# Attention values of two heads by 64-column matmuls into one PSUM bank, their denominators into the other

### What does this kernel compute?

```python
h = rmsnorm(x, g_pre); proj = h @ w_in               # x: (32, 2048, 1024)
val, gate = proj[..., :1024], proj[..., 1024:]
y_pool = pool_mixer(val[..., :384])                  # causal window means, linear map
y_ssm  = s5_mixer(val[..., 384:768])                 # complex diagonal scan, GELU, GLU
y_att  = memory_attention(val[..., 768:], mem)       # 4 heads of 64, 256 memory tokens
out = (concat(y_pool, y_ssm, y_att) * silu(gate)) @ w_out
x = x + rmsnorm(out, g_post)
```

### What was edited?

`Vv` now holds V alone: 256 columns for each half of the tokens. A tile of 64 columns of ones stands beside it. `values` issues eight matmuls of 64 columns of weights instead of four of 128: for each half of the tokens, the values of the two heads into partitions 0 to 63 and 64 to 127 of the first bank of `pX`, and then, with the ones as weights, the denominators into the same partitions of the second bank. So values and denominators of a head stand in the same partitions, and `den_inverse` takes one logarithm over 128 partitions, `att_scale` is one multiplication over 128 partitions, and `V_copy` is one cast. The wait for the ones moves from VectorE's first `V_copy` to TensorE's `values` of quarter 0 of tile 0. The semaphores' counts follow (`den` two per quarter instead of three, `ya` one instead of two, `V_cp` one per batch instead of four); the waits on them elsewhere keep their places, as in the lines of `state_in` and `y_out`.

```diff
-        Vv = sb("Vv", 8 * 128, BF16)
+        Vv = sb("Vv", 2 * 256, BF16)
+        ones = sb("ones", 64, BF16)
...
             def den_inverse(n, u):
                 e.wait_ge(pvmm.sem, pvmm.at(n, u))
                 if u > 0:
-                    e.wait_ge(ya.sem, ya.at(n, u - 1, 1))
-                e.activation(out=ld.v(np_=64), in_=pX.v([[1, 512]], p0=64, np_=64), func=AF.Ln).then_inc(den.sem, 1)
-                e.activation(out=ld.v(p0=64, np_=64), in_=pX.v([[1, 512]], off=512, np_=64),
-                             func=AF.Ln).then_inc(den.sem, 1)
-                e.wait_ge(den.sem, den.at(n, u, 1))
+                    e.wait_ge(ya.sem, ya.at(n, u - 1))
+                e.activation(out=ld.v(), in_=pX.v([[1, 512]], off=512), func=AF.Ln).then_inc(den.sem, 1)
+                e.wait_ge(den.sem, den.at(n, u, 0))
                 e.activation(out=ld.v(), in_=ld.v(), func=AF.Exp, scale=-1.0).then_inc(den.sem, 1)
...
             def att_scale(n, u):
                 a, half = divmod(u, 2)
-                e.wait_ge(den.sem, den.at(n, u, 2))
+                e.wait_ge(den.sem, den.at(n, u, 1))
...
-                for hh in range(2):
-                    e.tensor_tensor(out=yaT.v([[1, 512]], off=1024 * a + 512 * half, p0=64 * hh, np_=64),
-                                    in0=pX.v([[1, 512]], off=512 * hh, p0=64 * hh, np_=64),
-                                    in1=ld.v(p0=64 * hh, np_=64), op=ALU.mult).then_inc(ya.sem, 1)
+                e.tensor_tensor(out=yaT.v([[1, 512]], off=1024 * a + 512 * half), in0=pX.v([[1, 512]]), in1=ld.v(),
+                                op=ALU.mult).then_inc(ya.sem, 1)
...
             def V_copy(b):
                 e.wait_ge(kvmm.sem, kvmm.at(b, 1))
-                for hh in range(2):
-                    for mc in range(2):
-                        e.tensor_copy(out=Vv.v([[512, 2], [1, 64]], off=(2 * hh + mc) * 128 + 64 * hh),
-                                      in_=pX.v([[128, 2], [1, 64]], off=512 + 256 * mc + 64 * hh)).then_inc(V_cp.sem, 1)
+                e.tensor_copy(out=Vv.v(), in_=pX.v([[1, 512]], off=512)).then_inc(V_cp.sem, 1)
...
-            e.wait_ge(Vones.sem, 1)
             V_copy(0)
...
-            e.memset(Vv.v(), 1.0).then_inc(Vones.sem, 1)
+            e.memset(ones.v(), 1.0).then_inc(Vones.sem, 1)
...
                 elif u > 0:
-                    e.wait_ge(ya.sem, ya.at(n, u - 1, 1))
-                for hh in range(2):
-                    for mc in range(2):
-                        ins = e.matmul(pX.v([[1, 512]], off=512 * hh),
-                                       lhsT=Vv.v([[1, 128]], off=((2 * a + hh) * 2 + mc) * 128),
-                                       rhs=PT.v([[1, 512]], off=(mc * 2 + hh) * 512), start=mc == 0, stop=mc == 1)
+                    e.wait_ge(ya.sem, ya.at(n, u - 1))
+                else:
+                    e.wait_ge(Vones.sem, 1)
+                for mc in range(2):
+                    for part in range(2):
+                        for hh in range(2):
+                            w = ones.v() if part else Vv.v([[1, 64]], off=mc * 256 + a * 128 + 64 * hh)
+                            ins = e.matmul(pX.v([[1, 512]], off=512 * part, p0=64 * hh, np_=64), lhsT=w,
+                                           rhs=PT.v([[1, 512]], off=(mc * 2 + hh) * 512), start=mc == 0,
+                                           stop=mc == 1)
                 ins.then_inc(pvmm.sem, 1)
```

More of the change, by code:

```diff
@@ L245, in build_nc @@
         kT_cp = sig("kT_copied", range(NB))
-        V_cp = sig("V_copied", [(b, k) for b in range(NB) for k in range(4)])
+        V_cp = sig("V_copied", range(NB))
         umm = sig("u_matmul", [(n, j) for n in tn for j in range(8)])
@@ L278, in build_nc @@
         pvmm = sig("pv_matmul", [(n, u) for n in tn for u in U])
-        den = sig("den_inverse", [(n, u, k) for n in tn for u in U for k in range(3)])
-        ya = sig("att_scaled", [(n, u, h) for n in tn for u in U for h in range(2)])
+        den = sig("den_inverse", [(n, u, k) for n in tn for u in U for k in range(2)])
+        ya = sig("att_scaled", [(n, u) for n in tn for u in U])
         att_g = sig("att_gated", [(n, a) for n in tn for a in range(2)])
@@ L1077, in att_gate @@
                 e.wait_ge(gate.sem, gate.at(n, GATES.index(6 + a)))
-                e.wait_ge(ya.sem, ya.at(n, 3, 1))
+                e.wait_ge(ya.sem, ya.at(n, 3))
                 e.tensor_tensor(out=Gt.v([[1, 1024]], off=(6 + a) * 1024), in0=yaT.v([[1, 1024]], off=1024 * a),
@@ L1257, in glu @@
                         e.wait_ge(kT_cp.sem, kT_cp.at(tiles[n + 1][0]))
-                        e.wait_ge(V_cp.sem, V_cp.at(tiles[n + 1][0], 3))
+                        e.wait_ge(V_cp.sem, V_cp.at(tiles[n + 1][0]))
                 else:
@@ L1303, in state_in @@
                 elif c == 1 and n > 0:
-                    e.wait_ge(ya.sem, ya.at(n, 1, 1))
+                    e.wait_ge(ya.sem, ya.at(n, 1))
                 elif c == 1:
@@ L1307, in state_in @@
                 elif n == 0:
-                    e.wait_ge(ya.sem, ya.at(0, 3, 1))
+                    e.wait_ge(ya.sem, ya.at(0, 3))
                 else:
@@ L1370, in scores @@
                         e.wait_ge(kT_cp.sem, kT_cp.at(tiles[n][0]))
-                        e.wait_ge(V_cp.sem, V_cp.at(tiles[n][0], 3))
+                        e.wait_ge(V_cp.sem, V_cp.at(tiles[n][0]))
                 else:
```

### What does the profiler show before the change?

How to read it: one execution, slowest core, us unless ns; L and a number is a source line. 1 busy time by engine, 2 the same in 40 slices (tenths; PEclk the granted TensorE clock), 3 DMA queues, 4 the chain that set the end, 5 groups by cost and what they waited for, 6 DMA issues and landing times.

```text
span 1261.0 us, 18387 instructions; the slowest of 8 cores (1256.9 to 1261.0 us)
## 1 busy us (share of the span) xinstructions
PE 1001.9 (79%) x6056; PEld 499.3 (40%) x6056; DVE 791.4 (63%) x995; ACT 634.2 (50%) x850; POOL 409.2 (32%) x535
## 2 busy tenths in 40 slices
PE   2366859797989879878889788987898889979772
PEld 2344414443454334533454244433453344424331
DVE  4566539656855678467954786467855596477521
ACT  4433368564365545555565536553655437543421
POOL 3730104413252216322542226221632235221331
PEclk9568779898999999999999999998999899998997
DMA  7452500226330570147031642066123722162037
GB/s 216 145 134 68 86 0 1 84 51 161 107 101 18 136 182 30 56 90 192 37 117 27 158 135 81 4 153 165 34 85 79 164 76 84 37 162 70 0 81 187
DMA packets 34909, 119.52 MB, mean 95 GB/s; under 512 B 4160, under 2 KB 5888, under 8 KB 34816
## 3 DMA queue, kind: packets, MB, share of 16 engines
q0 software_dynamic: 11952, 37.30, 17.9%
q1 hardware_dynamic: 20560, 72.65, 16.7%
q10 hardware_dynamic: 2304, 8.39, 2.2%
HBM read 88.50 MB, written 33.55 MB: 97 GB/s over the span
## 4 chain that ended last, share of the span: by engine, by line
PE 36%; DVE 30%; issue 14%; ACT 9%; POOL 6%; DMA 4%; DVEq 1%; SPq 0%; POOLq 0%; ACTq 0%
PE ps_all L1269 13%; DVE late L762 5%; PE ps_all L1263 5%; PE ps_all L1438 4%; PE ps_all L1248 4%; DVE late L761 4%; DVE SA L795 3%; DVE yaT L784 3%; DVE late L795 3%; DVE late L764 2%; DVE late L774 2%; POOL late L1096 2%; PE ps_all L1237 2%; PE ps_all L1392 1%; ACT hb L427 1%
## 5 line engine op out<-in xcount | busy, mean ns | idle before, releaser
L1269 PE MATMUL ps_all<-hT,wi 128*128 128x512 bf16 x1664 | 389.9, 392 | 1.7 <-ACT wi L359 1.6
L1438 PE MATMUL ps_all<-late,Gt 128*128 128x512 bf16 x1024 | 247.2, 389 | 22.4 <-DVE late L774 18.9
L1269 PEld LDWEIGHTS ps_all<-hT,wi 128*128 128x128 bf16 x1664 | 162.7, 101 | 199.3 <-issue 27.8
L1438 PEld LDWEIGHTS ps_all<-late,Gt 128*128 128x128 bf16 x1024 | 95.8, 99 | 151.5 <-issue 52.1
L774 DVE SCALAR_TENSOR_TENSOR late<-ps_all,st_out,gpost 128x1024 f32<-128x1024 f32 x64 | 82.1, 1283 | 115.1 <-POOL st_out L1061 101.0
L691 DVE TENSOR_SCALAR hb<-xn,st_in 128x1024 bf16<-128x1024 f32 x72 | 75.0, 1041 | 83.5 <-POOL st_in L1046 71.8
L1067 POOL DMA_DIRECT2D late<-x x64 | 57.1, 893 | 171.1 <-DVE late L774 161.6
L1079 POOL TENSOR_TENSOR Gt<-yaT,PT 128x1024 bf16<-128x1024 bf16 x16 | 40.2, 2512 | 212.7 <-ACT PT L466 212.7
L1248 PE MATMUL ps_all<-wi,hT 128*128 128x384 bf16 x512 | 96.3, 334 | 11.6 <-ACT hT L378 7.4
L795 DVE TENSOR_TENSOR_SCAN SA<-Up 96x1040 f32<-96x1040 bf16 (+1 forms) x32 | 76.4, 2388 | 35.7 <-ACT Up L455 35.2
L409 ACT ACTIVATE PT<-ps_all 128x1024 bf16<-128x1024 f32 x64 | 65.3, 1020 | 60.9 <-PE ps_all L1375 60.8
(11 more groups left out here) (133 smaller groups left out, 1570.2 us busy)
## 6 DMA issues: line engine op xcount, KB each, us to landing
xn<-x SPq DMA_DIRECT2D x64, 512.0 KB, 4.2
late<-x POOLq DMA_DIRECT2D x64, 512.0 KB, 5.8
out<-late SPq DMA_DIRECT2D x64, 512.0 KB, 3.1
Gt<-w_in ACTq DMA_DIRECT2D x16, 512.0 KB, 4.6
xn<-mem SPq DMA_DIRECT2D x8, 512.0 KB, 5.6
late<-w_out POOLq DMA_DIRECT2D x8, 256.0 KB, 9.7
wkv<-w_kv POOLq DMA_DIRECT2D x8, 128.0 KB, 5.7
wg<-w_glu POOLq DMA_DIRECT2D x3, 192.0 KB, 3.6
```

The costliest lines, as they stand in the source:

```text
L1269: ins = e.matmul(bank.v([[1, 512]], off=512 * h), lhsT=wi.v([[1, 128]], off=dc * 2048 + col), rhs=hT.v([[1, 512]], off=dc * 1024 + 512 * h ...
L1438: ins = e.matmul(bank.v([[1, 512]], off=512 * h), lhsT=Gt.v([[1, 128]], off=c * 1024 + j * 128), rhs=wo.v([[1, 512]], off=c * 1024 + 512 * ...
```

### How fast was the old version?

| | |
|---|---|
| median of 3 runs | 1266.43 us (1265.23 to 1266.84) |
| span of the profiled execution, slowest core | 1261.0 us (cores: 1256.9 to 1261.0) |
| TensorE busy with matmuls | 1001.9 us, 79% |
| VectorE busy | 791.4 us, 63% |
| ScalarE busy | 634.2 us, 50% |
| GpSimd busy | 409.2 us, 32% |
| TensorE mean granted clock, median of the dies | 0.920 and 0.933 |

### What did the forecast say?

It took stages, not one busy engine, to bound the kernel, with VectorE's scaling on the path. -19.9 + 1.4 - 2.0 - 0.7 - 0.2 = -21.4 us, with 8.7 of clock regained -30.1: 1236 us, range 1227 to 1253.

### Did it help?

New time over old: 0.977, so faster.

| | before | after |
|---|---|---|
| median | 1266.43 us | 1237.16 us (1233.53 to 1238.30, 4 runs) |
| span of the profiled execution, slowest core | 1261.0 us | 1236.1 us |
| mean span of the eight cores | 1259.3 us | 1230.1 us |

The ratio is 0.977, with an interval of 0.9752 to 0.9787: faster by 29.3 us at the median, where 30.4 was forecast (1236).

A forecast was written before the change was run, and what follows sets the result against it.

The forecast's parts named there:

- The scaling: VectorE, tiles 1 to 7: one multiplication instead of two saves 0.71 us a quarter, 2.84 a tile, 19.9 us in all.
- GpSimd's statistics move along: Ahead of `out_norm` 3, GpSimd itself waits for `out_norm` 2, so gains pass through; rival that it takes them back: 1255 us, 0.07.
- The logarithm: ScalarE saves 0.59 us per quarter, but in tiles 1 to 7 this gains nothing, as the projection delays the square.
- The matmuls: TensorE's eight half-width `values` matmuls run in pairs, 0.24 us more per call; 0.10 on the path 14 times, 1.4 us.
- the case with exposed loads: Rival at `values`: pairs overlap but each shows one load time, 0.11 us; 1253 us, chance 0.14 together with no overlap.
- Tile 0 and V: Tile 0 gains 2.0 us from the logarithm and 0.7 from its last scaling; one V cast gains 0.2.
- The clock at `y_out` 0: TensorE's wait there falls from 3.32 to about 1.5 us, regaining six sevenths of 10.1 us lost clock, 8.7 us.
- The clock at `state_in` 1: TensorE's wait there falls only from 3.28 to about 2.6 us, so none of 9.8 us lost clock is regained.
- what follows `y_out` 0 hangs on it and moves as a whole: Pool chunks, their copy and VectorE's window sums behind `y_out` 0 shift together with it, with no loss counted.

The follow-up runs named there:

- e12: Changed kernel with quarter 1's scaling ahead of `out_norm` 3, quarter 3's ahead of `out_norm` 6, six unread matmuls between the groups of `y_out` 2: 1199.2 us.
- e3: Changed kernel with two logarithms of 64 partitions per quarter again, one scaling: 1236.9 us, ratio 0.9796 to the kernel before.
- e4: Changed kernel with the eight `values` matmuls reordered, four of one array half first, then four of the other: 1234.8 us, ratio 0.9774 to the kernel before.
- e5: Kernel before with twelve matmuls that nobody reads put into TensorE's wait ahead of `y_out` 0: 1256.6 us, ratio 0.9932 to the kernel before.
- e6: Changed kernel with ten matmuls that nobody reads put ahead of `state_in` 1: 1226.6 us, ratio 0.9688 to the kernel before.
- e10: Changed kernel with scaling 1 ahead of `out_norm` 3, six unread matmuls ahead of `y_out` 0 and six between the groups of `y_out` 2: 1207.5 us.
- e11: Kernel before with only scaling 1 moved ahead of `out_norm` 3 in VectorE's list: 1238.6 us, ratio 0.9784 to the kernel before.
- e2: Changed kernel with two scalings of 64 partitions per quarter again, one logarithm: 1266.0 us, ratio 1.001 to the kernel before.
- e1: Changed kernel's half-width matmuls and single V copy, but two logarithms and two scalings per quarter: 1273.1 us, ratio 1.0072 to the kernel before.
- e9: Changed kernel with scaling 1 ahead of `out_norm` 3 and six matmuls that nobody reads ahead of `y_out` 0: 1211.2 us, ratio 0.9567 to the kernel before.
- e7: Changed kernel with scaling 1 moved ahead of `out_norm` 3 in VectorE's list: 1213.5 us, ratio 0.9579 to the kernel before.
- e8: Changed kernel with all values matmuls into one array half and denominators by 128 columns of ones, none side by side: 1245.2 us, ratio 0.9828 to the kernel before.

### Why was the prediction right, and where not?

**The scaling** (-19.9): right in kind, short in size. Scalings 1 and 3, which TensorE waits for, gave 0.72 each (1.55 us from their start to TensorE's before, 0.83 after). Scalings 0 and 2 have VectorE's next instruction behind them; it started 1.43 us after the pair and starts 0.60 us after the one instruction: 0.83. That is 3.1 us a tile, not 2.84. The error is that durations were subtracted, where the distance between two starts counts. Tile 3's stage without the `state_in` stretch fell from 44.54 - 2.72 = 41.82 to 38.90, by 2.92 where 2.64 was predicted. That GpSimd's statistics move along was right (VectorE's wait for them ahead of `out_norm` 3 is 2.57 in both). For quarter 3 the argument was not needed: `out_norm` 7 does not stand in its way, but `out_norm` 6, which e12 moves.

**The logarithm** (nothing in tiles 1 to 7): right, by the 0.56 us of idle ScalarE and by e3.

**The matmuls** (0.24 a call): the call has 0.11 ahead and 0.12 behind its 0.86, 0.23. Eight loads of 110 to 112 ns are hidden in the 0.98 us, so the case with exposed loads (1253 us) is out. On the path it is 0.17 per call in quarter 0 instead of 0.10 (`out_square` 1 from the first scores, 8.01 to 8.18 us), so the room there was 0.06 us and not 0.14. The Trainium skill's "TensorE: Matmul & The Clock Gate", Part 3, "The mechanism", says that loads overlap only with matmuls of another row group, and that matmuls start in program order; the hidden loads and e4 differ from both, and the measurement decides. The Trainium skill's "TensorEngine Tiling (Array Packing)", Key Properties, says that tiles operate independently; e4 agrees.

**Tile 0 and V** (-2.9): -2.4 on the profiled cores, up to the scores of tile 1.

**The clock at `y_out` 0** (-8.7): -8.4 on the profiled cores, six of seven stretches as predicted, and e5 shows it by itself. In the mean over the eight cores it is -9.9 (43.29 to 33.39).

**The clock at `state_in` 1** (0): -1.0. The wait came out at 2.57 as predicted (about 2.6). e6 shows that its clock was there to be had when TensorE is kept busy in that wait.

**What failed: "what follows `y_out` 0 hangs on it and moves as a whole".** It does not: TensorE and VectorE move apart. Where the clock is full from `y_out` 1 on, TensorE is at `y_out` 2 some 1.7 us sooner, VectorE's rotations are not sooner by as much, the wait passes 2.6 us, and the matmuls behind it run at a clock of 0.81. That is +5.0 behind `y_out` 2 and +1.7 of wait, against -2.9 ahead of it: 3.8 us that the prediction had at nothing. In the twelve kernels without matmuls put in at `y_out` 2, seven tiles on each of eight cores, all 138 tiles with full clock ahead of `y_out` 2 have 9.0 us or more behind it, and of the other 534 only 15. e10 shows that it is the clock. One scaling instead of two goes with it, but is not all of it: stretches of 9.0 us or more, of 56, are 0 before, 0 in e11, 3 in e5, 6 in e2 and 8 in e1, and with one scaling 24 in the changed kernel, 25 in e3, 29 in e4, 23 in e6, 20 in e9, but 10 in e7 and 5 in e8. Why the clock is full from `y_out` 1 on in these tiles and not in others is not settled.

That the median came out 1 us from the forecast is in part luck: against these 3.8 us stand the stages without `state_in` 1, which gave 21.1 us instead of 18.5, and `state_in` 1, which gave 1.0 instead of nothing, 3.6 together.

### What carries over to other kernels?

Before an instruction on the path is shortened, look at where it stands in its engine's list: two lines exchanged gave as much as this whole change, and both together more than either. Price an instruction by the distance between starts, and look at what it has in partitions: 64 cost what 128 do. TensorE's long waits cost their own length and often the clock behind them (behind 3.3 us of wait at `y_out` 0, 39 of 56 stretches in the kernel before), and time that one engine saves can be waited away at the next place where it needs another: follow the tile to its end.

### What did the runs show of the hardware?

By the records of e4 the two column halves of TensorE run their matmuls independently, so that matmuls for the second half start ahead of earlier ones for the first: all four of V have begun before the first of the ones at 539.01, and in the call after it the two rows of four keep 0.21 us or more between starts, each for itself. And on VectorE one instruction of 128 partitions frees the engine for the next after 0.60 us, where two of 64 take 1.43.
